# First multiply-add of a short convolution, and its edge copies, on ScalarE instead of VectorE

## The diff under test

For each channel tile ScalarE now makes the first tap with the bias, z = pbuf · w2 + b, and copies the two edge columns between `pbuf` and `conv_end`. It waits for VectorE's product in `pbuf` first, and these instructions stand ahead of the casts (`after`) in ScalarE's program. VectorE waits for ScalarE's count (`z_begun`) and goes on with the second tap.

```diff
@@ ScalarE
                         act.copy(alike(sg[ps][:, :], ps), cols(main[k], ps)).then_inc(main_drained[k], 1)
+                        j, w, pb = 2 * i + k, WIDTH[ps], pbuf[ps]
+                        bend = [convc[:, bass.ds(j, 1), q:q + 1].rearrange("p a q -> p (a q)") for q in (2, 3)]
+                        s_ch, pair_ch = (3 * k + 1) % 2, base + C_PAIR + 3 * i + (3 * k + 1) // 2
+                        if ps:
+                            act.copy(pb[:, 0:2], row_of(conv_end, j)).then_inc(z_begun, 1)
+                        act.wait_ge(main_drained[s_ch], pair_ch + 2)
+                        if ps == 0:
+                            act.copy(row_of(conv_end, j), pb[:, w:w + 2]).then_inc(z_begun, 1)
+                        act.wait_ge(z_used, DC * ps + j + 1)
+                        act.activation(z[ps][:, :], pb[:, 2:w + 2], ACT.Identity, bias=bend[1], scale=bend[0]) \
+                            .then_inc(z_begun, 1)
                         if ps:
                             for tile in range(3 * k, 3 * k + 3):
                                 after(base + C_PAIR + 3 * i + tile // 2, tile % 2)
@@ VectorE, conv(i)
-                        if ps:
-                            steps.then(dve.tensor_copy(pb[:, 0:2], row_of(conv_end, j)))
                         spare(2 * C_PAIR + 6 * i + 3 * k)
                         dve.wait_ge(main_drained[k], pairs[0] + 2)
                         dve.wait_ge(tile_done, 2 * pair_ch + s_ch + 1)
@@
                         dve.sem_inc(merged_done, 1)
-                        dve.wait_ge(z_used, DC * ps + j + 1)
                         w = WIDTH[ps]
-                        if ps == 0:
-                            steps.then(dve.tensor_copy(row_of(conv_end, j), pb[:, w:w + 2]))
-                        steps.then(dve.tensor_scalar(zs[:, :], pb[:, 2:w + 2], c_of(2), c_of(3), ALU.mult, ALU.add))
+                        dve.wait_ge(z_begun, 2 * (DC * ps + j) + 2)
                         steps.then(dve.scalar_tensor_tensor(zs[:, :], pb[:, 1:w + 1], c_of(1), zs[:, :],
                                                             ALU.mult, ALU.add))
```

More of the change, by code:

```diff
@@ L520, in build @@
         merged_done = sem("merged_done")
+        z_begun = sem("z_begun")
         z_ready = sem("z_ready")
@@ L2057, in mixers @@
                     with dve.Fori(0, DC // 2) as i:
-                        inside = steps.enter(i, 2 * 4)
+                        inside = steps.enter(i, 2 * 2)
                         conv(i)
```

## What the kernel has to compute

```python
q, k, v, g_ret, cb, cc, ch, gate_r, gate_c = jnp.split(a @ w_in[i], offsets, axis=-1)
z = causal_short_conv(cc * ch, conv_w[i], conv_b[i])    # depthwise over time, CONV_K = 3, plus a bias
y_conv = (cb * z) @ w_conv_up[i]
merged = jax.nn.sigmoid(gate_r) * y_ret + jax.nn.sigmoid(gate_c) * y_conv
h = h + merged @ w_out[i]
```

## The kernel as it stood

| | |
|---|---|
| time, median of 3 runs | 3484.05 us (3480.83 to 3484.58) |
| span of the profiled execution | 3483.0 us |
| TensorE matmuls busy | 3376.4 us (97%) |
| VectorE busy | 2507.3 us (72%) |
| ScalarE busy | 1254.5 us (36%) |
| GpSimd busy | 2173.2 us (62%) |
| chain that ended last | PE 85%, DVE 10%, ACT 2%, issue 1%, DMA 1% |

### Profiler output for the unedited kernel

One profiled execution on the slowest core, in us unless ns is written; L12 is line 12 of the kernel. 1 busy time (PEld: TensorE's weight loads), 2 busy tenths in 40 slices (PEclk: granted clock), 3 DMA queues, 4 the chain that ended last, 5 costly groups with the idle time before them and its releaser, 6 DMA issues.

```text
span 3483.0 us, 58436 instructions
## 1 busy us (share of the span) xinstructions
PE 3376.4 (97%) x22387; PEld 3324.1 (95%) x22387; DVE 2507.3 (72%) x4214; ACT 1254.5 (36%) x1979; POOL 2173.2 (62%) x1426
## 2 busy tenths in 40 slices
PE   8899999989999989999999999999999999999997
PEld 7899989989999989999999999999999999999986
DVE  5614467877786666998989999744667666667667
ACT  2210131132121233455655655653333333333342
POOL 6588775324778665666666665755565666565645
PEclk9999999999999999999999999999999999999998
DMA  4234432212899778888898988988989998989823
GB/s 160 83 122 125 138 118 74 63 51 72 300 314 315 264 250 278 281 308 311 312 325 307 336 304 295 326 291 286 344 310 333 333 316 291 321 317 332 292 72 103
DMA packets 324301, 851.07 MB, mean 244 GB/s; under 512 B 27664, under 2 KB 125456, under 8 KB 320784
## 3 DMA queue, kind: packets, MB, share of 16 engines
q0 software_dynamic: 110592, 402.70, 31.8%
q1 hardware_dynamic: 92160, 300.62, 26.4%
q10 hardware_dynamic: 121360, 145.25, 12.3%
HBM read 756.20 MB, written 92.27 MB: 244 GB/s over the span
## 4 chain that ended last, share of the span: by engine, by line
PE 85%; DVE 10%; ACT 2%; issue 1%; DMA 1%; POOL 0%; DVEq 0%; ACTq 0%
PE main L785 53%; PE main L1071 25%; PE scr L1009 4%; DVE rows L1833 1%; DVE scr L1840 1%; PE scr L890 1%; DVE res L2322 1%; PE scr L800 1%; PE main L1113 1%; DVE fg L2321 1%; DMA rows<-v_rows,s_idx 0%; DVE rowb L2325 0%; DVE a_lo L1865 0%; DVE hot L2124 0%; DVE eq L1778 0%
## 5 line engine op out<-in xcount | busy, mean ns | idle before, releaser
L661 POOL TENSOR_TENSOR w_lo<-raw,w_hi 128x1024 fp32r<-128x1024 f32 x206 | 534.2, 2593 | 395.9 <-ACT w_hi L1165 387.3
L785 PE MATMUL main<-mix_hi,w_hi 128*128 128x320 f32 (+1 forms) x2808 | 680.1, 316 | 16.0 <-DVE mix_lo L1664 6.8
L785 PE MATMUL main<-mix_hi,w_lo 128*128 128x320 f32 (+1 forms) x2808 | 669.4, 312 | 0.0
L785 PE MATMUL main<-mix_lo,w_hi 128*128 128x320 f32 (+1 forms) x2808 | 669.3, 312 | 0.0
L1840 DVE SCALAR_TENSOR_TENSOR scr<-rows,s_dot,scr 128x1024 f32<-128x1024 f32 x381 | 489.1, 1284 | 169.3 <-DMA rows<-v_rows,s_idx 139.7
L785 PEld LDWEIGHTS main<-mix_hi,w_hi 128*128 128x128 f32 x2808 | 474.6, 189 | 18.6 <-issue 7.4
L694 POOL DMA_INDIRECT rows<-u_rows,s_idx x384 | 395.7, 1031 | 141.0 <-issue 68.5
L1833 DVE CUSTOM_DVE_ANT_0 rows<-rows,scr 128x1024 f32<-128x1024 f32 x384 | 446.4, 1215 | 49.4 <-PE main L785 26.0
L785 PE MATMUL main<-a_hi,w_hi 128*128 128x320 f32 (+1 forms) x1728 | 463.8, 323 | 17.3 <-DVE a_lo L1865 7.7
L785 PEld LDWEIGHTS main<-mix_lo,w_hi 128*128 128x128 f32 x2808 | 477.5, 189 | 0.0
L785 PEld LDWEIGHTS main<-mix_hi,w_lo 128*128 128x128 f32 x2808 | 477.1, 189 | 0.0
(11 more groups left out here) (274 smaller groups left out, 5063.3 us busy)
## 6 DMA issues: line engine op xcount, KB each, us to landing
raw<-stream SPq DMA_DIRECT2D x480, 512.0 KB
gate_d<-gbuf ACTq DMA_DIRECT2D x20, 2048.0 KB, 9.6
act_d<-actb ACTq DMA_DIRECT2D x120, 320.0 KB
gate_in<-gate_d ACTq DMA_DIRECT2D x30, 1280.0 KB
h<-act_d SPq DMA_DIRECT2D x120, 320.0 KB, 15.0
rows<-u_rows,s_idx POOLq DMA_INDIRECT x384
rows<-v_rows,s_idx POOLq DMA_INDIRECT x384
score_d<-stage ACTq DMA_DIRECT2D x16, 320.0 KB
```

The costliest lines, as they stand in the source:

```text
L661: pool.tensor_tensor(w_lo[:, s, :], raw[:, s, :], w_hi[:, s, :].bitcast(F32), ALU.subtract) \
L785: last = pe.matmul(main[s][:, dst:dst + n], wt[:, s, c * P:(c + 1) * P], rows[:, c, src:src + n], start=(c == 0 and wt is w_hi and rows is ...
```

## Timing with the edit

Run time went up by 2.0%.

The changed kernel takes 3553.22 us (median of 5 runs, 3549.84 to 3558.48), the kernel before beside it 3484.58 us: 68.6 us more, a ratio of 1.0199 with a 95% interval of 1.0187 to 1.0212. The profiled execution spans 3553.9 us. That is slower, as forecast, and 5 us above the upper end of the predicted range.

What follows compares the result with a forecast made beforehand. The prediction took TensorE to bound the second pass: stalls of 5.7 us for each of 8 channel tiles, 45 us, plus up to 5 us for a late VectorE, gave 3533 us, range 3522 to 3548.

Steps and rivals of the forecast that it cites:

- TensorE bounds the convolution of the second pass: Second pass: TensorE busy in all of 174 us, VectorE idle for 26 us, so removing VectorE work wins nothing.
- the cast for the third weight tile (cb): ScalarE's queue, second pass: this cast now waits for the product of cc and ch, one stall per channel tile.
- TensorE idles 5.7 us each time, 45 us in all: Second pass, 8 channel tiles: product, new operation, cast and low half in series, 4.97 us, plus hand-overs of about 0.7.
- two of its terms: In the stall's chain: ScalarE's new operation, priced as its copy at 0.69 us, and GpSimd's low half at 2.41 us.
- VectorE may come late to the product: Second pass: VectorE late to the product of cc and ch by about 0.6 us, adding up to 5 us.
- the sum's price for the matmuls behind each idle time: Second pass, after each stall: the sum counted only idle time and hand-overs, with no term for slower matmuls.
- a lower clock: TensorE: the stalls could lower its clock, named as possible above the sum, with no size given.
- held-back gathers: GpSimd: the stalls could hold back its gathers, named as possible above the sum, with no size given.

## Afterwards

### Why the prediction was right in its cause and too low in its size

The main cause of the slowdown is the wait for VectorE's product that the change puts ahead of the casts in ScalarE's program. With that wait alone added to the kernel before, and no work moved, it took 3544.33 us, 60.2 us more; with all of the work moved but the cast for the cb tile put ahead of the wait, it took 3484.6 us, against 3484.17 us before.

- That TensorE bounds the convolution of the second pass, so that the freed VectorE time is worth nothing: right. With the cast ahead of the wait, VectorE was busy 128.84 us in a stretch of 174 us where it had been busy 148.18 us, TensorE stayed busy in all of it, and the time was the same (the 95% interval of the ratio is 0.9989 to 1.0008).
- That the cast for the third weight tile (cb) of each channel tile now waits for the product of the first two, once for each channel tile and in the second pass alone: right. TensorE waits 8 times for the low half of these weights, 50.5 us in all. In the first pass, where GpSimd makes both halves, it is busy for 102.89 of 103 us, against 102.84 before.
- That TensorE idles 5.7 us each time, 45 us in all, for the chain of product, ScalarE's operation, cast and low half: the chain is right, two of its terms were a little small. ScalarE's operation took 0.92 us and had been priced as a copy at 0.69; the low half took 3.04 us instead of 2.41. The idle time came to 6.27 to 6.37 us. The Trainium skill, ScalarE: Activation LUTs, section "What ACT_TABLE_LOAD costs", gives an activation 186 ns plus 0.833 ns a column and about 93 ns for each per-partition operand; for 640 columns with scale and bias that makes an estimate of 0.91 us, and the trace agrees with 0.92.
- That VectorE may come late to the product, for up to 5 us in all: it didn't. With the longer stage VectorE stood idle ahead of the product (3.09 us in one channel tile, 24.6 us in the 8) and, in that tile, started 0.11 us after the last matmul. That this allowance and the small terms nearly cancel is luck: the forecast had some 49 us in all for the idle times, and they were 50.5 us, which alone would have given about 3535 us.
- The step that failed is the sum's price for the matmuls behind each idle time. It took them at full speed, so the price was nothing; a lower clock was named as something that could come on top and had no term. By the count of matmuls below it came to 17.8 us. Behind each of the 8 idle times the granted clock was 0.50 for a part of the next tile. These are the 6.8 us that begin with the cb tile, for each of the first four channel tiles (the next four repeat them); the first count in brackets is of TensorE's matmuls, and the third number from the end is the mean granted clock:

```profile
895.89:902.69 6.80, 6.80 (x37) 6.80 (x38) 1.21 (x4) 0.00 (x0) 5.99 (x5) 0.78 0.83 291
924.91:931.71 6.80, 6.80 (x32) 6.80 (x33) 2.42 (x6) 0.00 (x0) 5.92 (x5) 0.65 0.83 273
954.75:961.55 6.80, 6.79 (x29) 6.80 (x30) 1.21 (x4) 0.00 (x0) 5.99 (x5) 0.59 0.82 288
984.91:991.71 6.80, 6.80 (x27) 6.80 (x28) 1.28 (x4) 0.00 (x0) 5.92 (x5) 0.55 0.79 263
```

At full clock a pair of matmuls starts every 0.293 us, so 6.8 us hold 6.8 / 0.1466 = 46.4 matmuls. The eight stretches hold 250 instead of 371; the missing 121, at 0.1466 us, are 17.8 us. With the 50.5 us of waiting that makes 68.3 us. The last product of the stage came 68.3 us later, and the measured loss is 68.6 us; so inside the stage nothing is left for the other thing that the prediction named as possible on top, held-back gathers. With matmuls put into the idle times, so that TensorE didn't rest, the clock stayed at 1.00, the same 6.8 us held 46 matmuls each time, and the kernel took 3540.38 us instead of 3553.22 us, though each cb tile started no earlier behind the tile ahead of it.

The Trainium skill, TensorE: Matmul & The Clock Gate, section "HAM oscillation — how this bites in real kernels", describes this form of loss for a kernel that waits for transfers: a wait ahead of each tile in which the clock falls, so that every tile starts slow. The trace agrees: 8 waits, 8 tiles that start at 0.50.

The prediction could have carried the term, and the trace of the kernel before has a row for it. Later in that trace TensorE waits once for 6.81 us ahead of such matmuls, and these are the 6.8 us behind that wait:

```profile
1231.69:1238.49 6.80, 6.80 (x32) 6.80 (x33) 6.61 (x8) 3.64 (x5) 6.17 (x4) 0.65 0.01 2
```

They hold 32 matmuls instead of 46.4, which is 2.1 us lost, and 8 times that is an estimate of 17 us. The row is not quite the same case, as there the clock was at 0.50 already when the wait began.

### What to carry to other kernels

An engine that is idle for most of the time (ScalarE is busy for 36% here) can still have a queue in which one instruction is urgent: before an operation with a new wait goes there, look at what stands behind it in program order, and put it behind whatever feeds the bottleneck. Here the place of one cast, ahead of the wait or behind it, is the difference between nothing and 68.6 us. The moved work itself won nothing in either place, as VectorE was not what the stage waited for. And when a change makes a fully busy TensorE rest between tiles, price the rest twice: its own length, and what the matmuls behind it lose at the lower clock, here 50.5 and 17.8 us.

### What the runs showed of the hardware

- How long TensorE stayed at the lower clock differed from wait to wait although the waits were alike (6.27 to 6.37 us): the mean clock in the 6.8 us behind them was 0.78, 0.65, 0.59 and 0.55, and the same four again. With the shorter idle times of 4.87 to 5.31 us, from the added wait alone, the clock fell as well (0.55 to 0.79 in the same stretches).
- Operations of VectorE and GpSimd took longer where they overlapped. In one channel tile of the kernel before, the first tap on VectorE took 2.25 us, where it started half a microsecond after GpSimd's low half; with the wait added to that kernel it ran ahead of the low half and took 0.61 us. The other way round, in the changed kernel the low half took 3.04 us where VectorE's third tap had started 0.06 us ahead of it, and 2.41 us in the kernel before, where no tap ran ahead of it. The Trainium skill, SBUF — State Buffer, section "SBUF: two separate sides", says that the two share a pair of ports, which VectorE uses for operations with two inputs in SBUF or in a mode that takes both ports, and which the one that starts first keeps for its whole instruction. The overlaps in these timelines agree in direction, though the low half lost 0.63 us where 0.83 us of the tap were left, and no run here changed that alone.
